# Rotary transposes two turns behind, a norm's products among the last residual tiles, and the delta rule's row factors by DMA

## The diff under test

Three things change. In the rotary branch the sums of squares of all tiles come first, then one ScalarE step makes all the rates, and the transpose of tile i is issued two turns after its rotation. In `out` and `down` the last two weight pieces of the second half are kept and the products run tile by tile; the following norm's squares, residual sum, transposing products and gains are issued between the tiles. In the delta stage the rows of beta and log-decay go to DRAM once, and the DMA queue spreads a row over 128 partitions (128x768) for each head and direction; key times key is made once for a head from the unweighted keys, copied by ScalarE for the backward direction, and multiplied by decay and beta on VectorE; key times query is made once too.

```diff
 def tokens_tensor(k, key, act, tiles, norm=None):
...
+    kept = indices[-2:] if norm is not None else indices[-1:]
...
+    for x, tile in enumerate(tiles):
+        for i in kept:
+            ins = product(i, *tile)
+            k.user_of[i] = banks[tile[0]]
+        ins.then_inc(*k.filled(banks[tile[0]]))
+        if norm is not None and x >= 2:
+            norm_product(k, norm, x - 2)
+    if norm is not None:
+        for t in range(len(tiles) - 2, len(tiles)):
+            norm_product(k, norm, t)
...
+def norm_vector_joined(k, n, residual):
+
+    count = len(n["tiles"])
+    for t in range(count + 2):
+        if t < count:
+            residual(t)
+        if t >= 3:
+            gain_vector(k, n, t - 3)
+        if 1 <= t <= count:
+            turner_vector(k, n, t - 1)
+    gain_vector(k, n, count - 1)
...
+def rope_units():
+
+    for i in range(0, NT, 2):
+        yield [("rope_sum", x) for x in range(i, min(i + 2, NT))]
+    yield [("rope_rate", None)]
+    for i in range(NT + 2):
+        yield ([("rope_turn", i - 2)] if i >= 2 else []) + ([("rope", i)] if i < NT else [])
...
-        yield from alternate(kind_units("a", l), ([("rope", i)] for i in range(NT)))
+        yield from alternate(kind_units("a", l), rope_units())
...
+        for i, rows in enumerate((beta, cum)):
+            ac.dma_start(k.t["scratch_rates"][i], rows).then_inc(*k.up("rates_stored", step=16))
...
-def open_tensor(k, s, h, d):
...
-    for name in ("beta", "cum"):
...
-        for x, (a, b) in enumerate(TWO):
-            ins = pe.matmul(k.view(key, P, 512 * x, 512 * x + b - a), select, s[name][part, a:b], start=True, stop=True)
...
+def open_sync(k, s, h):
+
+    sp, rows = k.sp, k.t["scratch_rates"]
+    sp.wait_ge(*k.at("rates_stored", "all"))
+    for d in range(2):
+        for mark in k.ends(("direction", h - 2, d)) if h >= 2 else ():
+            sp.wait_ge(*mark)
+        at = 32 * d + h
+        sp.dma_start(set_of(s, h, d)["grown"][:, :], rows[1, at:at + 1, :].to_broadcast([P, T2])).then_inc(
+            *k.up(f"cum_in_{d}", h, step=16))
+    for d in range(2):
+        if h:
+            sp.wait_ge(*k.at("triangle", h - 1, d))
+        if d:
+            sp.wait_ge(*k.at("unit", h, 1))
+        at = 32 * d + h
+        sp.dma_start(weighing(s, d)[:, :], rows[0, at:at + 1, :].to_broadcast([P, T2])).then_inc(
+            *k.up(f"beta_in_{d}", h, step=16))
...
-    ve.tensor_tensor(b["a"][:, :], head["conv"][1](0, T2), k.view(key, P, 0, T2), ALU.mult).then_inc(*k.read(key))
...
 def gram_tensor(k, s, h, d):
-    pe, b, head = k.pe, set_of(s, h, d), s["heads"][h % 2]
+
+    if d:
+        return
...
-        ins = pe.matmul(k.view(key, P, x.start, x.stop), kT[:, x], b["a"][:, x], start=True, stop=True)
+        ins = pe.matmul(k.view(key, P, x.start, x.stop), kT[:, x], kT[:, x], start=True, stop=True)
...
+def gram_scalar(k, s, h, d):
...
+    ac.activation(b["lt"][:, :], k.view((h, "kk"), P, 0, T2), ACT.Copy).then_inc(*k.up("gram_copied", h, "kk"))
+    ac.wait_ge(*k.full((h, "qk")))
+    ac.activation(b["qk"][:, :], k.view((h, "qk"), P, 0, 512), ACT.Copy).then_inc(*k.up("gram_copied", h, "qk"))
...
+    ve.tensor_tensor(b["lt"][:, :], b["lt"][:, :], weighing(s, d)[:, :], ALU.mult).then_inc(*k.up("triangle", h, d))
```

More of the change, by code:

```diff
@@ L577, in features_tensor, with tokens_tensor @@
     k.user_of[i] = key
-def tokens_tensor(k, key, act, tiles, spare=()):
+def tokens_tensor(k, key, act, tiles, norm=None):
     pe = k.pe
@@ L584, in tokens_tensor @@
     total = sum(k.pieces[i][2] for i in indices)
+    begins = dict(zip(indices, itertools.accumulate([0] + [k.pieces[i][2] for i in indices])))
     banks = {}
@@ L589, in tokens_tensor, with product @@
             pe.wait_ge(*mark)
-    done = 0
-    for i in indices:
+    def product(i, t, first, rows):
         w, n = k.operands(i)
         cols = k.pieces[i][3]
-        pe.wait_ge(*k.ready(i))
[L595 to L604, removed]
@@ L610, in rms_scalar @@
-def rms_scalar(k, n):
[L612 to L621, removed]
+        for kt in range(n):
+            at = begins[i] + kt
+            ins = multiply(pe, k.view(banks[t], rows, 0, cols), act(at, first, rows), columns_of(w, kt, 0, cols),
+                           at == 0, at == total - 1)
@@ new lines, in product @@
+        return ins
+    kept = indices[-2:] if norm is not None else indices[-1:]
+    for i in indices[:-len(kept)]:
+        pe.wait_ge(*k.ready(i))
+        for tile in tiles:
+            ins = product(i, *tile)
+        ins.then_inc(*k.up("weights_used", i))
+    for i in kept:
+        pe.wait_ge(*k.ready(i))
+    for x, tile in enumerate(tiles):
+        for i in kept:
+            ins = product(i, *tile)
+            k.user_of[i] = banks[tile[0]]
+        ins.then_inc(*k.filled(banks[tile[0]]))
+        if norm is not None and x >= 2:
+            norm_product(k, norm, x - 2)
@@ new lines, in tokens_tensor, with square_scalar_tile @@
+    if norm is not None:
+        for t in range(len(tiles) - 2, len(tiles)):
+            norm_product(k, norm, t)
+def square_scalar_tile(k, n, t):
+    ac, (i, first, rows) = k.ac, n["tiles"][t]
+    if "ready" in n:
+        ac.wait_ge(*n["ready"](t))
+    ac.wait_ge(*k.now("squared"))
+    ac.activation(n["junk"][0:rows, 0:D], n["source"](i), ACT.Square, scale=D ** -0.5,
+                  accum_out=n["squares"][0:rows, t:t + 1]).then_inc(*k.up("squared", n["tag"], t))
+    ac.wait_ge(*k.at("squared", n["tag"], t))
+    ac.activation(n["squares"][0:rows, t:t + 1], n["squares"][0:rows, t:t + 1], ACT.Sqrt,
+                  bias=k.eps[0:rows, :]).then_inc(*k.up("rooted", n["tag"], t))
@@ L624, in norm_rate @@
+def rms_scalar(k, n):
+    for t in range(len(n["tiles"])):
+        square_scalar_tile(k, n, t)
 def norm_rate(k, n, t):
@@ L646, in norm_out, with norm_product @@
     return norm_ends(n, t, j)[0] if n["gained"] is None else n["gained"][:, j, :, 0:n["tiles"][t][2]]
-def norm_tensor(k, n):
[L651 to L662, removed]
+def norm_product(k, n, t):
+    pe, (i, first, rows) = k.pe, n["tiles"][t]
+    x = n["source"](i)
+    pe.wait_ge(*k.at("turner", n["tag"], t))
+    for j in range(2):
+        key = ("norm", n["tag"], t, j)
+        for mark in k.open(key, k.turn("main", range(8))):
+            pe.wait_ge(*mark)
+        for b in range(4):
+            ins = pe.matmul(k.view(key, P, b * P, b * P + rows), x[:, (4 * j + b) * P:(4 * j + b + 1) * P],
+                            n["turner"][0:rows, t % 2, 0:rows], start=True, stop=True)
+        ins.then_inc(*k.filled(key))
@@ L665, in norm_scalar, with high_scalar @@
+def norm_tensor(k, n):
+    for t in range(len(n["tiles"])):
+        norm_product(k, n, t)
+def high_scalar(k, n, t):
+    for j in range(2):
+        k.ac.wait_ge(*(k.at("shifted", n["tag"], t, j) if n["shift"] is not None else k.emptied(("norm", n["tag"], t, j))))
+        k.ac.activation(norm_ends(n, t, j)[0], norm_out(n, t, j), ACT.Copy).then_inc(*k.up("u_hi", n["tag"], t, j))
 def norm_scalar(k, n):
-    ac = k.ac
     rms_scalar(k, n)
-    if n["gained"] is None:
-        return
+    if n["gained"] is not None:
+        for t in range(len(n["tiles"])):
+            high_scalar(k, n, t)
@@ L670, in norm_scalar, with norm_scalar_joined @@
+def norm_scalar_joined(k, n):
     for t in range(len(n["tiles"])):
-        for j in range(2):
-            ac.wait_ge(*(k.at("shifted", n["tag"], t, j) if n["shift"] is not None else k.emptied(("norm", n["tag"], t, j))))
-            ac.activation(norm_ends(n, t, j)[0], norm_out(n, t, j), ACT.Copy).then_inc(*k.up("u_hi", n["tag"], t, j))
+        square_scalar_tile(k, n, t)
+        if t >= 3:
+            high_scalar(k, n, t - 3)
+    for t in range(len(n["tiles"]) - 3, len(n["tiles"])):
+        high_scalar(k, n, t)
@@ L683, in turner_vector, with gain_vector @@
                      ALU.mult).then_inc(*k.up("turner", n["tag"], t))
+def gain_vector(k, n, t):
+    ve, (i, first, rows) = k.ve, n["tiles"][t]
+    gain, shift = n["gain"], n["shift"]
+    for j in range(2):
+        key = ("norm", n["tag"], t, j)
+        out = norm_out(n, t, j)
+        view = k.view(key, P, 0, 512).rearrange("p (k t) -> p k t", k=4)[:, :, 0:rows]
+        ve.wait_ge(*k.full(key))
+        if t and n["gained"] is not None:
+            ve.wait_ge(*k.at("u_lo", n["tag"], t - 1, j))
+        ve.tensor_tensor(out, view, spread(gain[:, 4 * j:4 * j + 4], 2, rows), ALU.mult).then_inc(*k.read(key))
+        if shift is not None:
+            ve.wait_ge(*k.emptied(key))
+            ve.tensor_tensor(out, out, spread(shift[:, 4 * j:4 * j + 4], 2, rows),
+                             ALU.add).then_inc(*k.up("shifted", n["tag"], t, j))
 def norm_vector(k, n):
-    ve = k.ve
-    gain, shift = n["gain"], n["shift"]
     turner_vector(k, n, 0)
-    for t, (i, first, rows) in enumerate(n["tiles"]):
+    for t in range(len(n["tiles"])):
         if t + 1 < len(n["tiles"]):
             turner_vector(k, n, t + 1)
```

(138 more changed lines are left out.)

115 lines of the change are left out of this document (68 added, 47 removed).

## The computation

```python
# first block, layer l: rotary branch's inputs, residual sums, norms
y_b = axial_rope_attention(rms_norm(bq, qk_norm_q[l]), rms_norm(bk, qk_norm_k[l]), bv, row, col, key_ok)
...
h = h + merged @ w_out[l]
u = rms_norm(h, ln_ffn[l])
h = h + (silu(u @ w_ffn_gate[l]) * (u @ w_ffn_up[l])) @ w_ffn_down[l]   # the next layer begins with rms_norm(h, ln_mix[l + 1])

# second block: chunked gated delta rule, one direction; gc is the running sum of log-decays, bc is beta
decay = exp(where(lower_incl, gc[..., :, None] - gc[..., None, :], -inf))
kk = einsum('nbhcd,nbhsd->nbhcs', kc, kc)
l_mat = where(lower_strict, bc[..., :, None] * kk * decay, 0.0)
rhs = concatenate([vc * bc[..., None], kc * (bc * exp(gc))[..., None]], axis=-1)
sol = triangular_solve(l_mat, rhs, lower=True, unit_diagonal=True)
qk = einsum('nbhcd,nbhsd->nbhcs', qc, kc) * decay
q_head = qc * exp(gc)[..., None]
```

## Baseline

| what | value |
|---|---|
| time, median of 3 runs (lowest to highest) | 4594.48 us (4579.97 to 4595.73) |
| profiled execution: time, span | 4592.09 us, 4590.6 us |
| TensorE (PE) busy | 3914.2 us, 85% of the span |
| VectorE (DVE), ScalarE (ACT), GpSimd (POOL) busy | 1551.8, 1318.9, 1291.4 us |
| mean granted TensorE clock | 0.877 |
| chain that ended last, by engine | PE 72%, DVE 12%, ACT 5%, POOL 3%, DMA 3%, issue 3% |
| first layer's mixer, 100 to 1000 us: PE waits for the rotary tiles (DVE tok) | 34.8 us in 5 waits |
| second layer's mixer, 1560 to 2300 us: the same | 32.0 us in 5 waits |
| end of the second layer's out product, 2440 to 2530 us: PE waits for DVE turner_ffn, POOL uT_lo | 4.9 us, 4.9 us |
| end of the first layer's down product, 1480 to 1560 us: PE waits for issue, DVE turner_mix | 5.0 us, 4.3 us |
| delta stage, 2950 to 3800 us: PE waits for ACT head_square, for the DMA of delta_tt | 46.6 us in 16 waits, 30.1 us in 4 |
| 1080 to 1100 us, around the first layer's second norm: PE, DVE, ACT, POOL busy | 13.30, 8.35, 13.40, 10.23 us of 20 |

### Its profile

How to read it: one execution, slowest core, us unless ns; L and a number is a source line. 1 busy time by engine, 2 the same in 40 slices (tenths; PEclk the granted TensorE clock), 3 DMA queues, 4 the chain that set the end, 5 groups by cost and what they waited for, 6 DMA issues and landing times.

```text
span 4590.6 us, 53497 instructions
## 1 busy us (share of the span) xinstructions
PE 3914.2 (85%) x22187; PEld 3284.5 (72%) x22187; DVE 1551.8 (34%) x2608; ACT 1318.9 (29%) x2270; POOL 1291.4 (28%) x1171
## 2 busy tenths in 40 slices
PE   5689877969999868986967999779998979797998
PEld 5467676858997757776966998557667774676777
DVE  1343324542430133323642330334334321224641
ACT  2222322242221222233233222233334320323222
POOL 2110112144553311112124554012222220433553
PEclk9777778979999977788988999878898879898999
DMA  5011111152342301111133443100010002231232
GB/s 177 21 42 35 34 49 44 53 155 78 125 143 74 102 28 42 42 35 56 63 106 108 138 138 101 61 19 20 21 34 19 10 14 66 82 98 55 92 92 83
DMA packets 140904, 316.18 MB, mean 69 GB/s; under 512 B 47990, under 2 KB 59638, under 8 KB 140406
## 3 DMA queue, kind: packets, MB, share of 16 engines
q1 hardware_dynamic: 122160, 278.72, 19.6%
q10 hardware_dynamic: 18502, 34.04, 2.2%
HBM read 285.59 MB, written 31.43 MB: 69 GB/s over the span
## 4 chain that ended last, share of the span: by engine, by line
PE 72%; DVE 12%; ACT 5%; POOL 3%; DMA 3%; issue 3%; ACTq 1%; SPq 1%; DVEq 0%; POOLq 0%
PE psum L219 69%; PE psum L222 3%; DVE conv L234 2%; DMA weights<-in_stream 1%; POOL weights_lo L228 1%; ACTq L255 1%; DVE head_conv L234 1%; POOL uT_lo L228 1%; ACT weights_hi L225 1%; ACT L225 1%; ACT score_ab L225 1%; SPq L255 1%; DVE tail L228 1%; DVE score_c L234 1%; DMA gate<-scratch_gate 0%
## 5 line engine op out<-in xcount | busy, mean ns | idle before, releaser
L228 POOL TENSOR_TENSOR weights_lo<-weights,weights_hi 128x1024 fp32r<-128x1024 f32 (+1 forms) x422 | 905.8, 2148 | 2337.2 <-ACT weights_hi L225 2337.2
L219 PE MATMUL psum<-uT_hi,weights_hi 128*128 128x264 f32 (+1 forms) x2816 | 872.6, 310 | 62.5 <-POOL weights_lo L228 30.0
L219 PE MATMUL psum<-uT_hi,weights_lo 128*128 128x264 f32 (+1 forms) x2816 | 853.0, 303 | 0.0
L219 PE MATMUL psum<-uT_lo,weights_hi 128*128 128x264 f32 (+1 forms) x2816 | 851.0, 302 | 0.0
L225 ACT ACTIVATE weights_hi<-weights 128x1024 fp32r<-128x1024 f32 (+1 forms) x422 | 404.5, 959 | 1114.3 <-PE psum L219 770.9
L219 PEld LDWEIGHTS psum<-uT_hi,weights_hi 128*128 128x128 f32 x2816 | 592.8, 210 | 98.2 <-issue 53.5
L219 PEld LDWEIGHTS psum<-uT_hi,weights_lo 128*128 128x128 f32 x2816 | 591.8, 210 | 0.0
L219 PEld LDWEIGHTS psum<-uT_lo,weights_hi 128*128 128x128 f32 x2816 | 590.4, 210 | 0.0
L219 PE MATMUL psum<-hT,weights 128*128 128x512 f32 (+1 forms) x736 | 267.2, 522 | 3.7 <-issue 3.3
L219 PE MATMUL psum<-weights_hi,middle_hi 128*128 128x512 f32 (+1 forms) x572 | 226.2, 395 | 9.7 <-POOL middle_lo L228 9.7
L219 PEld LDWEIGHTS psum<-hT,weights 128*128 128x128 f32 x736 | 140.7, 194 | 121.4 <-issue 114.5
(11 more groups left out here) (422 smaller groups left out, 6902.7 us busy)
## 6 DMA issues: line engine op xcount, KB each, us to landing
weights<-in_stream SPq DMA_DIRECT2D x443, 512.0 KB, 3.6
scratch_gate<-yT SPq DMA_DIRECT2D x32, 264.0 KB, 2.1
gate<-scratch_gate SPq DMA_DIRECT2D x32, 264.0 KB, 3.5
weights<-in_stream SPq DMA_DIRECT2D x64, 128.0 KB, 3.0
scratch_gate<-yT SPq DMA_DIRECT2D x32, 256.0 KB, 2.1
gate<-scratch_gate SPq DMA_DIRECT2D x32, 256.0 KB, 3.5
scratch<-scratch_row ACTq DMA_DIRECT2D x8, 528.0 KB, 11.4
scratch_h<-h ACTq DMA_DIRECT2D x8, 512.0 KB, 4.6
```

The source lines that it names most:

```text
L219: return self.engine.matmul(*a, **k) if self.engine else SILENT
L228: return self.engine.tensor_tensor(*a, **k) if self.engine else SILENT
```

## A guess before measuring

TensorE was taken to bound the kernel, 85% busy and 72% of the chain that ended last. Delta stage 68, rotary branch 40 and norms 12 sum to 120 us less: 4475 us, range 4425 to 4535 us.

## On the chip

The edit saved 1.4% of the run time.

The changed kernel takes 4529.73 us (median of four runs, 4512.26 to 4532.81) against 4588.42 us of the kernel before on the same chip: 58.7 us less, ratio 0.986 with a 95% interval of 0.9837 to 0.9883. A later set of four runs gave 4535.36 us against 4591.62 us, ratio 0.9877 (0.9859 to 0.9894). The forecast was 4475 us; the range of 4425 to 4535 us holds the time, near its upper end. The later set's 4535.36 us lies just above it.

The account below looks back on a forecast made before the run.

Parts of the forecast that it names:

- The rotary term: Rotary branch, both layers: delaying transposes two turns removes TensorE's waits for the rotated tile; 40 us of 67 kept.
- the step that failed: Delta stage: selecting products go, key and key-query products are halved; 68 us of 85 us of TensorE work kept.
- the right danger: Delta stage: removed products also filled TensorE's queue while directions waited on VectorE and ScalarE; hence 68 of 85 us kept.
- The norms' 12 us: Three joins (out in both layers, down in the first): the first wait goes, 4 us each, 12 in all.
- The way to slower: Delta stage: late broadcasts delay each of 8 heads 15 us, rotary waits only moved; about 4630 us, slower chance 0.04.

## Review

### Why the prediction was right in its direction and wrong in its size

The kernel became faster by 58.7 us (4529.7 against 4588.4 us); 120 us were forecast, and the time lies 5 us inside the upper end of the range. The main cause of the gain is the rotary part: alone it took the kernel from 4587.7 to 4543.3 us, 44 us. The main cause of the shortfall is the delta stage, where 68 us were forecast and the part is worth 9 to 14 us (with that part undone the kernel took 4544.0 us; the changed kernel 4529.7 us, and 4535.4 us in a later set).

- **The rotary term came out at its size, but half of it by luck.** The forecast was that the ten waits for a rotated tile, 66.8 us in both layers, would mostly go, that a part would move to other branches, and that 40 us of it would be time. All ten went, and the part alone measured 44 us. But more moved than was counted: waits for the differential branch's scores alone rose from 28.6 to 54.4 us, and with the rotary part alone TensorE's idle time in the two mixer stages fell by only 21.3 us. The other 21.0 us of the 42.3 us by which these stages became shorter are products: as many as before, they kept TensorE busy for 1373.5 instead of 1394.5 us. The granted clock of the whole execution rose from 0.873 to 0.878 in seven runs to 0.878 to 0.885 in four. The prediction had no term for that. Whether the clock rose because TensorE stood idle less was not tested apart.
- **The delta stage is the step that failed.** The prediction counted 85 us of products that leave TensorE, took it that TensorE hardly waits there (it waited 112.6 of 809 us), and kept 68 of them. It named the right danger (that the products filled TensorE's queue while directions waited on other engines) and gave it 17 us. What became of the 85 us: TensorE's busy time in the stage fell by 72 us, from 706 to 634 us, since the products that stayed took 13 us longer; its idle time rose by 61 us (its waits from 112.6 to 177.7 us); and 11 us were left, by which the stage shrank in the profiled executions. Seven of the eight head periods together took 670.1 us before and 666.9 and 673.2 us after, so in the run of heads almost nothing was gained. In one head the stretch from the w product to the next projection held 21.8 us of products in 22.4 us before and 12.1 us in 20.8 us after, and the projection behind it took 8.5 instead of 7.0 us, at a granted clock of 0.83 instead of 1.00. What was left uncovered: 12 tail factors on GpSimd that start only after the w products (7.0 us before, 8.6 us after), and VectorE's preparation of the next head, which stands in order ahead of the recurrence's state and itself waits for ScalarE's exponentials.
- **That the products were cover was tested by adding work.** With the selecting products put back as idle work the kernel had 56.5 us more TensorE work in the stage and became 15 to 21 us slower, so 35 us or more of the 56.5 us cost nothing. With two projections moved into their place the three new waits fell from 62 to 17 us, though the kernel became 49 us slower, since those projections had been covering the elimination's chain through DMA and GpSimd: that wait rose from 40 to 128 us. TensorE idled 24 us more in sum, and its products took 17 us longer at a granted clock of 0.79 instead of 0.82.
- **There is no single new bottleneck.** With the tail factors made early their 28 us of waits vanished, but the wait for the state rose from 21 to 41 us and the kernel took 4539.7 us, no faster than the changed kernel's 4529.7 and 4535.4 us. Several chains in the head have nearly the same length.
- **The norms' 12 us did not show in the medians**, though a gain of a few microseconds would not stand out there. With the rotary and the norm parts the kernel took 4544.0 us, with the rotary part alone 4543.3 us. The traces of these two show savings at the joins: from the first layer's merge to its feed-forward stage 113.8 to 110.5 us, from the second layer's merge to the end of its feed-forward products 333.5 to 328.6 us, and at the join of the two layers 15.2 to 12.1 us of waits. At that join one wait grew: TensorE waits 8.9 us for a low part of the weights, where it was 5.7 us, since two splits now stand behind the norm on GpSimd. From the first layer's feed-forward stage to the end of the second layer's attention the kernel with the norm part is 4.5 us slower (941.5 against 937.0 us). So some 8 us are gained and 4.5 us given back; how much of the latter is the split and how much the clock was not tried. The prediction looked at TensorE's waits only and not at what else stood in GpSimd's order.
- **The way to slower did not occur.** It was feared that the broadcasts would come late behind the DMA queue's other work and hold up each head by 15 us. They landed within 3.4 to 6.2 us (medians), and neither VectorE nor ScalarE waited for them.

GpSimd's two weight splits behind the norm, in the kernel with the rotary and norm parts (timeline: start, duration, idle before):

```profile
1511.68 2.50 POOL L229 TENSOR_TENSOR uT_lo<-gained_mix,uT_hi 128x512 fp32r<-128x512 f32 x2 [0.30 <-ACT uT_hi L226]
1514.14 4.63 POOL L229 TENSOR_TENSOR weights_lo<-weights,weights_hi 128x1024 fp32r<-128x1024 f32 x2
```

What stays open is the clock's share in the delta stage. The stage's granted clock was 0.84 in two executions of the unchanged delta code and 0.82 in a third, where the same products kept TensorE busy for 719 us instead of 706 us and the stage took 823 instead of 809 us. Every execution of the changed delta code showed 0.82 or less. Whether the change lowers the clock, which would explain up to some 13 us of the shortfall, can't be told from three executions of the unchanged code, though it was lower in the head that is told of above. Set against the slower of them, the change is worth 18 to 25 us (823 against 805 and 798 us).

### What to carry to other kernels

In an in-order engine that is 87 to 97% busy, work can be cover, that is, it fills time in which the engine would otherwise wait for others: before counting removed products as time, take the stretch between two dependent instructions, sum what other engines must do in it, and grant the removal only down to that sum. Look at the other engines' order too, since what is moved ahead of a chain on one engine exposes a chain on another, as the moved projections did. A wait that is removed where TensorE stands idle (the rotary tiles) gave some four to six times as much per microsecond as work removed where it was cover (44 of 67 us against 9 to 14 of 85 us). And when a time comes out as forecast, still compare idle and busy time of the bounding engine apart: here half of the 44 us were products that ran faster, which no term had counted.

### What the runs showed of the hardware

GpSimd's tail factors (keys times a decay, 128x128, 12 in a row for a head) got slower though nothing in them changed: a mean of 605 ns before (603 to 610), 718 ns after, with a minimum of 594 and a maximum of 1124 ns. In the head whose 12 tails took 8.62 us VectorE ran three operations with both inputs in SBUF (delta_qh, delta_u by the levels, delta_lt by beta) inside these 8.62 us, and the three tails that overlapped them longest took 1.06 to 1.12 us; before, the first of that kind began 0.35 us ahead of the end of the 7.00 us. Over all heads, 47 of the 96 tails had neither such an operation nor the six differences (which now read SBUF, not PSUM) beside them, and none of these took more than 603 ns; every one above 720 ns overlapped an operation with both inputs in SBUF. The Trainium skill says as much: "SBUF — State Buffer", section "Who interferes with whom", has a VectorE instruction with two SBUF inputs contend with a GpSimd instruction that reads SBUF. The traces agree, if only by coincidence in time; no run here took those operations away alone. With the delta part undone the mean was 602 ns again.

The products after the gaps were slower as well. In the changed kernel TensorE stood idle for 3.46 us in that head, between the w product and the next projection, and from the end of this wait on, 3231.8 to 3245.4 us, the granted clock was 0.50 (1.2 GHz), which reaches 2.9 us into the projection: its 16 products took 8.46 us, at 0.83 in the mean. Before, the clock fell to 0.50 twice in that stretch too, though TensorE was never idle there, but it was back at 1.00 (2.4 GHz) 2.4 us ahead of the projection, whose products took 7.03 us.

The same code differs between executions: up to the start of the delta stage the changed kernel's first profile took 2918 us, with TensorE busy for 2459 us, and five others with the same first block 2931 to 2947 us, with TensorE busy for 2472 to 2485 us. The same products took longer.
